# One step of a gMLP and forgetting-attention decoder: the output projection split by tokens, the phase order changed, and the last projection begun in the last attention phase

## The chip, the cores and the metric

The kernel runs on one core of one Trainium2 chip. Its time is the device time of one execution in microseconds (us): 1952.99 us, the median of three runs (1952.47 to 1953.95). The engines are TensorE (PE), VectorE (DVE), ScalarE (ACT), GpSimd (POOL) and SyncE (SP, which only issues DMAs here; POOL issues DMAs too). Each runs its own list of instructions in order, and they wait for each other by semaphores.

## The reference

One prompt of 1024 tokens and eight decode sequences of one token each (8 tokens of the batch, 1032 in all) go through two layers of width 1024. Cut to what is computed:

```python
# layer 0: chunked gMLP                      # layer 1: forgetting attention, 16 heads of 64
p  = (x*(1+scale)+shift) @ w_in + b_in       k, v, logf = shared_kv(x1)          # from layer 0's output
u, v, z = gelu(p_u), gelu(p_v), p_z          q, z = split((x1*(1+scale)+shift) @ w_in + b_in)
y  = u * (causal_mix(layer_norm(v)) + b_s) * silu(z)
y  = y @ w_out + b_out                       logits = q.k/8 + c_q - c_k, causal;  o = softmax(logits) @ v
x1 = layer_norm(alpha*x + (1+gate)*y)        x2 = layer_norm(alpha*x1 + (1+gate)*((o*silu(z)) @ w_out + b_out))
```

For the decode tokens, attention goes over a paged cache: 8 sequences with 4 pages each of 128 positions, found by a page table. The result holds the prompt's and the decode tokens' outputs, k, v, log-forget values and the normalised v of the decode tokens.

## The kernel before, in words

Activations lie with the feature on the partition and the tokens along the row. Every product in full precision is three matmuls (`three`, L1598 to L1600): each operand is split into a high part and a low rest, and low x high, high x low and high x high are added in one bank. The weights come in units of 128 x 8 x 128 numbers (512 KB): SP loads one of two `raw` slots, ACT makes the high part (`hi`, L619), DVE the low part (`lo`, L983), PE uses it and counts it off in `hl_used`, which frees the slot.

The order of the work is written out by hand in the list of each engine. The stages, with the times at which they run in the profile:

- To 690 us: v, z and u of layer 0. Then y is split into parts, in pieces.
- 690.65 to 878.24: the output projection of layer 0, `block_out`: 8 blocks of 128 features, each two units, 8 k-steps a unit, each in three thirds of 344 tokens. The result of a block is scaled by ACT (`fg`) and joined with x by DVE into `rT` (`r_ready`).
- To 949: layer norm, in eight tiles of 128 tokens, ring by ring: PE transposes a tile (`ln_forward`), DVE makes its statistics, ACT normalises it (`xhat`), PE transposes it back (`ln_backward`), ACT and DVE apply gain and bias (`x1f`), ACT makes `x_hi`, POOL `x_lo`. `decode_in` does the decode tokens' part of it on DVE beside the ring. Then PE makes the forget values (the f unit, in two halves of 512 tokens), and steps for the first pair of heads.
- 949 to 1732: attention, in eight phases of two heads each. A phase has `peak` (the maxima, whose inputs are KA and QA, the high and low parts of keys and queries), `scores`, DVE's `exponents`, ACT's probabilities, POOL's `p_low`, and `values`. Between these PE makes the `step`s of the next two heads: four weight units with 16 triples each, for k, q, v and z. Their results are taken out of the banks by ACT and, for z, by DVE (`z_evac`, L1283); `kq_low` (L1302) and `v_lo` (L1291) make low parts on DVE. Phases 1 to 6 are one loop. The last has no steps. In the end of a phase `gate_o` multiplies the attention's result with the gate, `invert` (L1386) makes the reciprocals of the softmax sums and `divide_o` applies them, for each half of the tokens.
- From 1732: y2 is split (`y2_high` on ACT, `y2_low` on DVE, L1309), then the last projection, 8 blocks of two halves with 8 triples each in two banks, with DVE joining each half into `r2T`. Beside it DVE computes the decode scores: for each page a product with the query (`score`, L1325) and a reduction (L1328), 32 of each; 8 pairs are put before the projection. POOL loads each set of four pages and four small forget pages (`load_set`, `load_f`, L559, L566) and the query row (`load_q`, L574) into two slots.
- From 1847.57: the decode attention's end and the last layer norm, which the change leaves as they are.

## Time and profile before

| | |
|---|---|
| median of three runs | 1952.99 us |
| profiled execution, its own time | 1950.93 us |
| its span, first to last instruction | 1949.5 us |
| mean granted clock of TensorE (1.00 is 2.4 GHz) | 0.955 |
| PE busy | 1790.8 us, 92% |
| DVE busy | 982.9 us, 50% |
| ACT busy | 654.7 us, 34% |
| POOL busy | 405.1 us, 21% |

A busy share is of the whole span; a stage can have another limit than the span as a whole. In the rows further down, a time is microseconds from the span's start. What stands in square brackets at a row's end is how long the engine had stood idle before it, and which instruction of which engine it waited for. Matmuls are pipelined, so that the distance between two starts, not the duration, is the rate. The numbers of matmuls in a window (x...) may fall short by a few per cent.

### The profile page before, as it was taken

What the parts mean: (1) busy time and instruction counts of PE and PEld (TensorE: products, weight loads), DVE (VectorE), ACT (ScalarE), POOL (GpSimd) and SP (SyncE); (2) the same over time, 40 slices, a digit from 0 to 9 for tenths busy, and PEclk for the clock granted to TensorE, in tenths of its full rate; (3) what the DMA queues carried; (4) which work ended last, traced back from release to release, by engine and by line L of the source; (5) the groups of instructions that cost most, each with busy time, mean ns of one, the idle gap of its engine ahead of it and who ended that gap; (6) DMA issues with size and microseconds to landing.
All of it is one profiled execution on the core that took longest, in us unless ns stands there. A gap on an engine that the chain in (4) does not pass through costs nothing.

```text
span 1949.5 us, 28116 instructions
## 1 busy us (share of the span) xinstructions
PE 1790.8 (92%) x10256; PEld 1554.4 (80%) x10256; DVE 982.9 (50%) x1462; ACT 654.7 (34%) x1006; POOL 405.1 (21%) x424
## 2 busy tenths in 40 slices
PE   5999989999999989995899999999998989679898
PEld 3999989999999979994787777777786867457643
DVE  6433354444444461117335555564646465689752
ACT  5311222222222261115335353535353536242220
POOL 0000011111011000003304241515151424354120
PEclk9999989999999999997899999999999999689998
DMA  7111022122222212211321111111202021328590
GB/s 316 44 43 43 32 87 85 67 75 86 75 86 68 73 65 67 75 44 54 100 66 65 52 69 54 54 54 54 75 33 75 32 75 44 121 96 304 170 413 37
DMA packets 46733, 172.03 MB, mean 88 GB/s; under 512 B 6138, under 2 KB 6778, under 8 KB 45394
## 3 DMA queue, kind: packets, MB, share of 16 engines
q1 hardware_dynamic: 29346, 111.91, 16.8%
q0 software_dynamic: 17328, 59.33, 8.6%
q8 instruction: 37, 0.61, 0.1%
q14 instruction: 22, 0.18, 0.0%
HBM read 145.68 MB, written 17.15 MB: 84 GB/s over the span
## 4 chain that ended last, share of the span: by engine, by line
PE 76%; DVE 12%; ACT 5%; issue 4%; POOL 1%; DMA 1%; DVEq 0%; SPq 0%; ACTq 0%; POOLq 0%
PE bank L1598 18%; PE bank L1600 18%; PE bank L1599 18%; PE bank L2031 3%; PE bank L1769 2%; PE bank L1828 2%; PE bank L1706 2%; PE bank L1879 2%; POOL p_lo L515 1%; PE bank L1858 1%; PE bank L1859 1%; PE bank L1881 1%; PE bank L1880 1%; DVE pages L1325 1%; ACT parg L872 1%
## 5 line engine op out<-in xcount | busy, mean ns | idle before, releaser
L1598 PE MATMUL bank<-h_hi,w_lo 128*128 128x344 f32 x1152 | 372.7, 323 | 0.8 <-DVE w_lo L983 0.5
L1599 PE MATMUL bank<-h_lo,w_hi 128*128 128x344 f32 x1152 | 367.6, 319 | 0.0
L1600 PE MATMUL bank<-h_hi,w_hi 128*128 128x344 f32 x1152 | 367.3, 319 | 0.0
L1598 PE MATMUL bank<-x_hi,w_lo 128*128 128x512 f32 x528 | 226.5, 429 | 26.1 <-DVE y2T L1283 25.6
L515 POOL TENSOR_TENSOR p_lo<-parg,p_hi 128x512 fp32r<-128x512 f32 (+1 forms) x192 | 204.0, 1077 | 211.6 <-ACT p_hi L874 209.7
L1598 PEld LDWEIGHTS bank<-h_hi,w_lo 128*128 128x128 f32 x1152 | 216.8, 188 | 1.9 <-DVE w_lo L983 0.7
L1599 PEld LDWEIGHTS bank<-h_lo,w_hi 128*128 128x128 f32 x1152 | 216.7, 188 | 0.5 <-issue 0.5
L1600 PEld LDWEIGHTS bank<-h_hi,w_hi 128*128 128x128 f32 x1152 | 216.5, 188 | 0.0
L1600 PE MATMUL bank<-x_hi,w_hi 128*128 128x512 f32 x528 | 212.7, 403 | 0.0
L1599 PE MATMUL bank<-x_lo,w_hi 128*128 128x512 f32 x528 | 212.3, 402 | 0.0
L1368 DVE SCALAR_TENSOR_TENSOR parg<-bank,cph,mb 128x512 f32<-128x512 f32 (+1 forms) x192 | 109.3, 608 | 174.4 <-PE bank L1861 128.5
L1598 PE MATMUL bank<-y_hi,w_lo 128*128 128x344 f32 (+1 forms) x512 | 175.7, 343 | 14.9 <-DVE y_lo L1309 7.7
L1599 PE MATMUL bank<-y_lo,w_hi 128*128 128x344 f32 (+1 forms) x512 | 173.7, 339 | 0.0
L1600 PE MATMUL bank<-y_hi,w_hi 128*128 128x344 f32 (+1 forms) x512 | 173.6, 339 | 0.0
L983 DVE TENSOR_TENSOR w_lo<-raw,w_hi 128x1024 fp32r<-128x1024 f32 x89 | 128.1, 1440 | 63.6 <-ACT w_hi L619 63.4
L872 ACT ACTIVATE parg<-parg 128x512 f32<-128x512 f32 (+1 forms) x192 | 98.9, 515 | 159.5 <-DVE parg L1368 159.5
L454 POOL TENSOR_TENSOR vcur<-V,vr 128x1024 f32<-128x1024 f32 x16 | 30.4, 1900 | 545.5 <-PE bank L1706 335.3
L1598 PEld LDWEIGHTS bank<-x_hi,w_lo 128*128 128x128 f32 x528 | 104.8, 198 | 43.1 <-DVE y2T L1283 26.2
L1342 DVE CUSTOM_DVE_ANT_0 bank<-bank,ckb 128x256 f32<-128x256 f32 (+7 forms) x128 | 95.1, 778 | 66.0 <-PE bank L1829 65.5
L1600 PEld LDWEIGHTS bank<-x_hi,w_hi 128*128 128x128 f32 x528 | 102.7, 195 | 23.7
L1599 PEld LDWEIGHTS bank<-x_lo,w_hi 128*128 128x128 f32 x528 | 103.9, 197 | 16.1
L1598 PEld LDWEIGHTS bank<-y_hi,w_lo 128*128 128x128 f32 x512 | 97.2, 190 | 24.3 <-issue 15.1
(303 smaller groups left out, 3026.8 us busy)
## 6 DMA issues: line engine op xcount, KB each, us to landing
raw<-units SPq DMA_DIRECT2D x105, 512.0 KB, 3.3
ada_ring<-w_ada SPq DMA_DIRECT2D x32, 512.0 KB, 3.2
pages<-cache_k POOLq DMA_DIRECT2D x32, 512.0 KB, 5.5
pages<-cache_v POOLq DMA_DIRECT2D x32, 512.0 KB, 11.3
ada_first<-w_ada SPq DMA_DIRECT2D x8, 1024.0 KB, 12.0
ckb<-scr_c POOLq DMA_DIRECT2D x16, 512.0 KB, 4.4
KX<-KA SPq DMA_DIRECT2D x32, 256.0 KB, 4.0
xb<-x_t SPq DMA_DIRECT2D x8, 512.0 KB, 4.2
```

The source lines that it names most:

```text
L515: g.tensor_tensor(p_lo[:, r, off:HALF], parg[:, r, off:HALF], p_hi[:, r, off:HALF].bitcast(F32), ALU.subtract).then_inc(S("p_ready"), 1)
L872: A(parg[:, r, off:HALF], parg[:, r, off:HALF], ACT.Exp, scale=SCALE).then_inc(S("p_exp"), 1)
L983: v.tensor_tensor(w_lo[:, slot, :, :], raw[:, slot, :, :], w_hi[:, slot, :, :].bitcast(F32), ALU.subtract)\
L1342: v.tensor_tensor_reduce(out=out, in0=out, in1=ckb[:, h, 0:(qt + 1) * P], scale=-1.0, scalar=3e38, op0=ALU.add, op1=ALU.min, accum_out=nmi ...
L1368: v.scalar_tensor_tensor(parg[:, r, off:HALF], ps[1 + slot][:, h, off:HALF], cph[:, h, kt:kt + 1], mb[:, h, off:HALF], ALU.add, ALU.add).t ...
L1598: mm(out, lhs_lo, rhs_hi, start=first, stop=False)
L1599: mm(out, lhs_hi, rhs_lo, start=False, stop=False)
L1600: return mm(out, lhs_hi, rhs_hi, start=False, stop=last)
L1706: last = mm(pair(3)[:, t * P:(t + 1) * P], vcur[:, t, :], rhs, start=True, stop=True)
L1769: last = mm(out, raw[:, slot, k, :], src[:, k, :], start=(k == 0), stop=(k == KB - 1))
L1828: mm(out[:, ks], QA[:, h, qs], KA[:, h, ks], start=True, stop=ks.stop < (qt + 1) * P)
L2031: last = mm(bank(6 + h), PZ[:, p, b, :], pages[:, s, p, h * 512:(h + 1) * 512], start=(b == 0 and p == 0), stop=False)
```

## The change

1. The output projection runs over the tokens in two passes: first tokens 0 to 639 (`TE`), in two parts of 320, then tokens 640 to 1031 in one part of 392. The weights are fetched and split a second time for the second pass (units `U_AGAIN` and on). The layer norm's transposes of tiles 0 to 4 stand between units of the second pass (`FORWARD_AT`, `BACK_AT`), tiles 5 to 7 behind it, mixed with the first half of the f unit. The forward transposes use one pair of banks in place of two, and the decode part (`decode_in`, `sample_sums(2)`) stands behind the second half of the f unit.
2. At a phase's end DVE takes the z bank out after the KA lows instead of at the very end; ACT's tanh is moved likewise. PE's last steps stand before the last `values`. The second half's sums have their own place (`rc`), and their reciprocals and the division stand behind the next phase's first peaks.
3. In the last phase ACT and POOL split y2's first six blocks, DVE the last two; PE makes 12 triples of the last projection between its other work, and after it the rest of block 0 and nearly all of block 1. Four banks are used instead of two.
4. Of every set of pages from the third on, the products of pages 1 and 3 are made by POOL, 12 of the 32; DVE keeps all reductions.

Several buffers lie in other places for it, which changes no instruction. The core of the diff:

```diff
-U_V, U_ZU, U_OUT, U_F, U_B, U_FA = 0, WB, 3 * WB, 4 * WB, 4 * WB + 1, 4 * WB + 1 + 4 * KB
+U_V, U_ZU, U_OUT, U_F, U_B, U_FA = 0, WB, 3 * WB, 5 * WB, 5 * WB + 1, 5 * WB + 1 + 4 * KB
...
+U_AGAIN = 4 * WB
+TE = 5 * P
...
+        def ln_pair(t, n0):
+
+            return 1 if n0 == 0 else t % 2
...
+        def by_pool(b, p):
+
+            return b >= 2 and p % 2 == 1
...
+        def out_parts(bb):
+
+            if bb < KB:
+                return [(bank(2 * (bb % 2) + t)[:, 0:TE // 2], t * TE // 2, (t + 1) * TE // 2) for t in range(2)]
+            return [(bank(bb % 2)[:, 0:TA - TE], TE, TA)]
...
+        FORWARD_AT = {0: 0, 2: 1, 5: 2, 8: 3, 11: 4}
+        BACK_AT = {2: 0, 5: 1, 8: 2, 11: 3, 14: 4}
...
+                c0, c1 = (0, TE) if bb < KB else (TE, T)
+                sp.dma_start(xb[:, bb % 2, c0:c1], x_t[:, bb % KB, c0:c1]).then_inc(S(f"xb_in{bb % 2}"), 16)
...
+            def product(b, p):
+
+                if p == 1:
+                    pool.wait_ge(S(f"pages_in{b % 2}"), 16 * NP * (b // 2 + 1))
+                    pool.wait_ge(S(f"qb_in{b % 2}"), 16 * (b // 2 + 1))
+                g.tensor_tensor(pages[:, b % 2, p, :], pages[:, b % 2, p, :], qbs[b % 2][:, :], ALU.mult)\
+                    .then_inc(S("qk_pool"), 1)
...
             load_set(cache_k, 0, 0)
+            y2_low(0)
+            y2_low(1)
             pool.wait_ge(S("tok_ready"), 1)
             pool.dma_start(scr_q, qtok1[:, :]).then_inc(S("scr_q"), 16)
             load_set(cache_k, 1, 1)
+            y2_low(2)
+            y2_low(3)
             pool.wait_ge(S("scr_q"), 16)
             pool.wait_ge(S("zs_done"), 4 * KB)
             pool.wait_ge(S("v_out"), 16 * KB)
             pool.wait_ge(S("k_out"), 16 * KB)
             pool.wait_ge(S("vt_done"), KB)
+            y2_low(4)
+            y2_low(5)
             p_low(KB - 1, 0)
             pool.wait_ge(S("nl_ready"), 16 * KB)
             load_q(0, 0)
...
-            with pool.Fori(1, NS // 2) as i:
-                for s in range(2):
-                    load_q(2 * i + s, s)
-                    pool.wait_ge(S("pages_used"), 2 * i + s - 1)
-                    load_set(cache_k, 2 * i + s, s)
-                    load_f(2 * i + s)
+            for b in range(2, NS):
+                load_q(b, b % 2)
+                pool.wait_ge(S("pages_used"), b - 1)
+                load_set(cache_k, b, b % 2)
+                load_f(b)
+                product(b, 1)
+                product(b, 3)
...
+                else:
+                    for k in range(KB - 2):
+                        y2_high(k)
...
+                else:
+                    hi(U_FA + 1, (U_FA + 1) % 2, (U_FA + 1) // 2 + 1, "mm", 12 * KB)
+                    y2_high(KB - 2)
...
                 if more:
-                    kq_high(j + 1)
-                take_sums(j, 1)
-                if more:
+                    kq_high(j + 1, 0)
+                    z_tanh(j + 1, 1)
+                    kq_high(j + 1, 1)
                     v_hi(j + 1)
-                    z_tanh(j + 1, 1)
+                take_sums(j, 1, more)
...
-            for t in range(TT):
-                layer_norm_stats(t, 0)
-                if t == 2:
-                    split_lo(0, 0)
-                if t >= 1:
-                    x1_back(t - 1)
-                if t == 1:
-                    decode_in()
-            x1_back(TT - 1)
+            for bb in range(2 * KB):
+                for s in range(2):
+                    n = 2 * (bb - KB) + s
+                    u = U_OUT + 2 * bb + s + 1
+                    if u > U_OUT + 2:
+                        lo(u, u % 2)
+                    if n - 1 in BACK_AT:
+                        x1_back(BACK_AT[n - 1])
+                    if n - 1 in FORWARD_AT:
+                        layer_norm_stats(FORWARD_AT[n - 1], 0)
...
+            dve.wait_ge(S("r_ready"), 2 * KB)
+            layer_norm_stats(5, 0)
+            layer_norm_stats(6, 0)
+            x1_back(5)
+            layer_norm_stats(7, 0)
+            split_lo(0, 0)
+            x1_back(6)
+            x1_back(7)
+            decode_in()
...
+                if by_pool(b, p):
+                    dve.wait_ge(S("qk_pool"), 2 * (b - 2) + (p + 1) // 2)
+                else:
+                    v.tensor_tensor(pages[:, b % 2, p, :], pages[:, b % 2, p, :], qbs[b % 2][:, :], ALU.mult)\
+                        .then_inc(S("qk_prod"), 1)
+                    dve.wait_ge(S("qk_prod"), n + 1 if b < 2 else 2 * NP + 2 * (b - 2) + p // 2 + 1)
...
-            kq_low(0)
+            kq_low(0, 0)
             z_evac(0, 0)
+            kq_low(0, 1)
             v_lo(0)
             z_evac(0, 1)
...
             def phase(j, more):
-                if not isinstance(j, int) or j > 0:
-                    invert(j - 1, 1, 0)
-                    invert(j - 1, 1, 1)
-                    divide_o(j - 1, 1)
+                later = not isinstance(j, int) or j > 0
...
+                if later:
+                    invert(j - 1, 1, 0)
...
+                if later:
+                    invert(j - 1, 1, 1)
                 exponents(j, 3)
+                if later:
+                    divide_o(j - 1, 1)
...
+                    lo(U_FA + 1, (U_FA + 1) % 2)
...
+                    y2_low(KB - 2)
...
                 if more:
-                    kq_low(j + 1)
+                    kq_low(j + 1, 0)
+                    z_evac(j + 1, 1)
+                    kq_low(j + 1, 1)
                 gate_o(j, 1)
                 if more:
                     v_lo(j + 1)
-                    z_evac(j + 1, 1)
...
+            gates(1, "fa_b_out")
...
+            y2_low(KB - 1)
...
+                if 1 <= b < KB - 1:
                     lo(U_FA + b + 1, (U_FA + b + 1) % 2)
...
+            def unit_out(bb, s):
+
+                u = U_OUT + 2 * bb + s
+                pe.wait_ge(S("lo_ready"), u + 1)
+                for k in range(s * KB, (s + 1) * KB):
+                    if bb == 0:
+                        pe.wait_ge(S("y_split"), k // 2 + 1)
+                        wait(pe, S("y_split_odd"), (k + 1) // 2)
+                    for out, c0, c1 in out_parts(bb):
+                        last = three(out, w_hi[:, s, k % KB, :], w_lo[:, s, k % KB, :], y_hi[:, k, c0:c1], y_lo[:, k, c0:c1],
+                                     k == 0, k == WB - 1)
+                last.then_inc(S("hl_used"), 1)
...
+                for s in range(2):
+                    unit_out(bb, s)
+                    n = 2 * (bb - KB) + s
+                    if n in BACK_AT:
+                        ln_backward(BACK_AT[n])
+                    if n in FORWARD_AT:
+                        ln_forward(FORWARD_AT[n], rT, 0)
...
+            ln_forward(5, rT, 0)
             pe.wait_ge(S("lo_ready"), U_F + 1)
-            for half in range(2):
-                pe.wait_ge(S("x1_ready"), TT // 2 * (half + 1))
-                for k in range(KB):
-                    last = token_step(bank(half), 0, half, k)
+            pe.wait_ge(S("x1_ready"), TT // 2)
+            for k in range(KB // 2):
+                token_step(bank(0), 0, 0, k)
+            ln_forward(6, rT, 0)
+            ln_backward(5)
+            for k in range(KB // 2, KB):
+                token_step(bank(0), 0, 0, k)
+            ln_forward(7, rT, 0)
+            ln_backward(6)
+            ln_backward(7)
+            pe.wait_ge(S("x1_ready"), TT)
+            for k in range(KB):
+                last = token_step(bank(1), 0, 1, k)
             last.then_inc(S("hl_used"), 1)
+            sample_sums(2)
             pe.wait_ge(S("s_in"), 1)
...
+            def fa_step(b, half, k):
...
+                    if b == 1:
+                        pe.wait_ge(S("arg_ready"), 24 * KB)
+                if k == 0 and b >= 2:
+                    pe.wait_ge(S("fg2_ready"), 2 * b + half - 3)
+                if b == 0 and half == 0:
+                    pe.wait_ge(S("y2_split"), k + 1) if k < KB - 2 else pe.wait_ge(S("y2_last"), k - KB + 3)
+                last = three(fa_bank(b, half), w_hi[:, slot, k, :], w_lo[:, slot, k, :],
+                             y2_hi[:, k, cs], y2_lo[:, k, cs], k == 0, k == KB - 1)
+                if k == KB - 1:
+                    last.then_inc(S("fa_mm"), 1)
...
+                def early(n):
+                    if not more:
+                        fa_step(0, n % 2, n // 2)
...
                 steps(14, 17)
+                early(0)
                 peak(j, 5)
                 steps(17, 20)
...
-                steps(61, 62)
+                steps(61, 64)
                 values(j, 11)
                 if more:
                     transpose_vt(j + 1)
-                steps(62, 64)
...
+            for half in range(2):
+                fa_step(0, half, KB - 2)
+            for half in range(2):
+                for k in range(KB - 1):
+                    fa_step(1, half, k)
...
+                    for k in range(KB - 1 if b < 2 else 0, KB):
+                        fa_step(b, half, k)
```
The order of the instructions on three engines, at three places. First PE at the end of the projection: `y_hi` with weights is the projection, `rT` and `xhat` the layer norm's transposes. Before, then after (a place in the middle of the second pass):

```order
L1598 MATMUL bank<-y_hi,w_lo 128x344
L1599 MATMUL bank<-y_lo,w_hi 128x344
L1600 MATMUL bank<-y_hi,w_hi 128x344
L1744 MATMUL bank<-ident,rT 128x128 [waits r_ready]
L1744 MATMUL bank<-ident,rT 128x128 x15
L1753 MATMUL bank<-ident,xhat 128x128 [waits ln_hat]
```

```order
L1671 MATMUL bank<-y_hi,w_hi 128x392
L1804 MATMUL bank<-ident,xhat 128x128 [waits ln_hat]
L1804 MATMUL bank<-ident,xhat 128x128 x7
L1797 MATMUL bank<-ident,rT 128x128 [waits ln_hat]
L1797 MATMUL bank<-ident,rT 128x128 x7
L1669 MATMUL bank<-y_hi,w_lo 128x392 [waits lo_ready]
```

The transposes of five tiles now stand between units of matmuls with 392 columns, and the unit behind them waits for the low part of its weights.

Next DVE at the end of a phase: `KA` and `QA` lows, the z evacuation into `y2T` (L1283, after it L1345), the gating of `y2T` by the bank, the low part of v (`Vst`). Before, then after:

```order
L1302 TENSOR_TENSOR KA<-kf,KA 64x1024 [waits kq_hi] x2
L1302 TENSOR_TENSOR QA<-qf,QA 64x1024 [waits kq_hi] x2
L1377 TENSOR_TENSOR y2T<-bank,y2T 64x512 [waits pv_done,zs_done]
L1378 TENSOR_TENSOR y2T<-bank,y2T 64x512
L1291 TENSOR_TENSOR Vst<-bank,Vst 128x8x2x64 [waits v_hi]
L1283 TENSOR_SCALAR y2T<-bank,kqvzS 128x512 [waits z_th2]
L1285 SCALAR_TENSOR_TENSOR y2T<-zth,y2T 128x512 [waits zs_done]
L1480 UNCONDITIONAL_BRANCH
L1480 ISA
L1386 RECIPROCAL parg<-parg 128x256 [waits o_sums]
```

```order
L1364 TENSOR_TENSOR KA<-kf,KA 64x1024 [waits kq_hi] x2
L1345 TENSOR_SCALAR y2T<-bank,kqvzS 128x512 [waits z_th2]
L1347 SCALAR_TENSOR_TENSOR y2T<-zth,y2T 128x512 [waits zs_done]
L1364 TENSOR_TENSOR QA<-qf,QA 64x1024 [waits kq_hi] x2
L1439 TENSOR_TENSOR y2T<-bank,y2T 64x512 [waits pv_done,zs_done]
L1440 TENSOR_TENSOR y2T<-bank,y2T 64x512
L1353 TENSOR_TENSOR Vst<-bank,Vst 128x8x2x64 [waits v_hi]
L1551 UNCONDITIONAL_BRANCH
L1551 ISA
L1417 ISA [waits arg_ready]
```

The z evacuation moved from last to second, v's low part to the end, and the reciprocals away from the next phase's start.

Last POOL in the loop over page sets: `fpg` are forget pages, `qb` the query row, `pages` the key pages. Before, then after:

```order
L566 DMA fpg<-cache_f 128x16
L574 ISA [waits qk_prod]
L574 DMA qb_122<-scr_q 128x1024
L558 ISA [waits pages_used]
L558 TENSOR_LOAD ptab
```

```order
L587 DMA fpg<-cache_f 128x16
L602 TENSOR_TENSOR pages<-pages,qb_120 128x1024 [waits qb_in0,pages_in0]
L602 TENSOR_TENSOR pages<-pages,qb_120 128x1024
L595 DMA qb_121<-scr_q 128x1024 [waits qk_prod]
L579 TENSOR_LOAD ptab [waits pages_used]
```

Two products stand between a set's last load and the next set's first, and the first of them waits until the set has landed.

## Rows read from the trace of the kernel before

**Rows 1.** Page, chain that ended last, share of the span by engine
```profile
PE 76%; DVE 12%; ACT 5%; issue 4%; POOL 1%; DMA 1%; DVEq 0%; SPq 0%; ACTq 0%; POOLq 0%
```

**Rows 2.** Windows: start:end us, length; busy PE, PEld, DVE, ACT, POOL; clock; DMA
```profile
690.65:878.24 187.59, 183.77 (x1152) 181.72 (x1152) 51.49 (x57) 49.61 (x60) 0.00 (x0) 0.99 0.19 65
...
878.50:949.00 70.50, 41.22 (x196) 35.95 (x196) 45.02 (x105) 35.09 (x62) 26.09 (x16) 0.73 0.21 62
...
1657.00:1732.00 75.00, 53.55 (x207) 36.48 (x206) 54.84 (x85) 27.41 (x53) 31.43 (x35) 0.75 0.25 79
...
1739.63:1847.57 107.94, 98.99 (x446) 78.82 (x446) 95.45 (x96) 21.91 (x26) 33.15 (x61) 0.98 0.67 225
```

**Rows 3.** Timeline, PE, projection: start us, us, engine, line, operation, idle before
```profile
718.10 0.40 PE L1598 MATMUL bank<-y_hi,w_lo 128*128 128x344 f32 x1 [0.60 <-ACT y_hi L707]
...
719.90 0.32 PE L1600 MATMUL bank<-y_hi,w_hi 128*128 128x344 f32 x1
...
727.42 0.32 PE L1600 MATMUL bank<-y_hi,w_hi 128*128 128x344 f32 x1
```

**Rows 4.** Groups by line, PE, 878.5 to 945 us: busy us, mean ns, idle
```profile
L1753 PE MATMUL bank<-ident,xhat 128*128 128x128 f32 x64 | 13.9, 389 | 21.8 <-ACT xhat L743 21.8
```

**Rows 5.** Timeline, all engines, layer norm to the first decode step
```profile
884.76 0.16 DVE L1203 SCALAR_TENSOR_TENSOR lnm<-lmv,lr 128x1 f32<-128x1 f32 x1
...
889.67 0.59 PE L1672 MATMUL bank<-red,ones 128*128 128x8 f32 x2 [2.36 <-DVE red L1081]
...
894.27 0.23 DVE L1230 TENSOR_TENSOR hS<-hS,mT 128x64 f32<-128x64 f32 x1
...
895.51 2.35 POOL L472 TENSOR_TENSOR x_lo<-x1f,x_hi 128x1024 fp32r<-128x1024 f32 x1
...
913.59 1.06 ACT L763 ACTIVATE x_hi<-x1f 128x1024 fp32r<-128x1024 f32 x1
...
914.97 2.36 DVE L1203 SCALAR_TENSOR_TENSOR lnm<-lmv,lr 128x1 f32<-128x1 f32 x1
...
937.60 2.40 POOL L472 TENSOR_TENSOR x_lo<-x1f,x_hi 128x1024 fp32r<-128x1024 f32 x1
...
949.11 1.09 PE L1769 MATMUL bank<-x1S,raw 128*128 128x9 f32 x6 [1.62 <-DVE fp L1247]
```

**Rows 6.** Waits of PE, 1000 to 1657 us: us, times, longest us
```profile
PE bank L1598 <- DVE y2T L1283: 25.6, 7, 4.2
```

**Rows 7.** Timeline, DVE and PE, boundary between phases 5 and 6
```profile
1558.31 2.47 DVE L1302 TENSOR_TENSOR KA<-kf,KA 64x1024 fp32r<-64x1024 f32 x2 [2.15 <-ACT KA L850]
...
1566.67 0.80 PE L1598 MATMUL bank<-x_hi,w_lo 128*128 128x512 f32 x1 [4.24 <-DVE y2T L1283]
...
1571.18 0.39 PE L1600 MATMUL bank<-x_hi,w_hi 128*128 128x512 f32 x1
...
1572.56 0.39 PE L1600 MATMUL bank<-x_hi,w_hi 128*128 128x512 f32 x1
...
1573.07 0.36 PE L1828 MATMUL bank<-KA,QA 128*128 128x256 f32 x1
```

**Rows 8.** Timeline, PE, POOL and DVE, last projection
```profile
1739.63 0.77 PE L1598 MATMUL bank<-y_hi,w_lo 128*128 128x512 f32 x1 [7.48 <-DVE y_lo L1309]
...
1752.08 0.54 POOL L574 DMA_DIRECT2D qb<-scr_q  x1 [0.16 <-issue]
...
1757.19 0.54 POOL L559 DMA_DIRECT2D pages<-cache_k  x1 [0.69 <-issue]
...
1761.96 0.55 POOL L566 DMA_DIRECT2D fpg<-cache_f  x1 [0.63 <-issue]
...
1765.74 1.21 DVE L1325 TENSOR_TENSOR pages<-pages,qb 128x1024 f32<-128x1024 f32 x1
...
1766.99 1.22 DVE L1328 TENSOR_REDUCE scol<-pages 128x16 f32<-128x1024 f32 x1
```

**Rows 9.** DMA issues, 1752 to 1815 us: KB each, median us to landing
```profile
pages<-cache_k POOLq DMA_DIRECT2D x20, 512.0 KB, 5.5
```

333 lines of the change are left out of this document (162 added, 171 removed).

## The prediction

> **What bounds the kernel now.** I read the chain that ended last first: TensorE (PE) holds 76% of it, VectorE (DVE) 12% [rows 1]. So nearly every microsecond in which PE has no matmul is paid, and the question for each edit is which PE wait it shortens and which it makes. The busy shares by stage say where those waits lie [rows 2]. In the output projection (690.65 to 878.24) PE is full and the clock is 0.99; nothing is to be had but by removing matmuls. In the layer norm behind it (878.5 to 949) PE is busy 41 of 70.5 us at clock 0.73. In the last attention phase (1657 to 1732) it is busy 53.6 of 75 at 0.75. In the last projection (1739.63 to 1847.57) PE shows 99.0 of 107.9, but DVE shows 95.5 and is the tighter of the two: a weight block is 48 matmuls of 512 columns, 11.0 us at the 0.23 us that one takes at full clock ((1572.56 − 1571.18)/6 [rows 7]), and eight make 88, while each of the eight took 13.5 on average. In between, phases 0 to 6 lose 25.6 us in seven waits of up to 4.2 us, all for the same DVE instruction, the evacuation of the z bank on line 1283 [rows 6].
>
> The sum below is made against the profiled execution, 1950.93 us (span 1949.5); the median of the three runs is 2.06 higher, and I add that at the end.
>
> **Part A, token-split projection and the first layer norm.** Matmul count and columns stay: 1152 x 344 = 768 x 320 + 384 x 392. But the first block is fed by the split of y, whose last piece lets k = 15 start at 718.10 whatever the width [rows 3]; the matmuls behind it do not shrink alike. A 344-column matmul takes (727.42 − 719.90)/48 = 0.157 us [rows 3]; scaled by columns 0.146 for 320 and 0.179 for 392. Before: 9 + 7 x 144 = 1017 x 0.157 = 159, to 877.5. After: 6 + 7 x 96 = 678 x 0.146 = 99, to 817; second pass 384 x 0.179 = 68.6, to 885.5. So 8 us are lost in the hidden part. Ten groups of eight transposes move into the second pass: a group cost 13.9/8 = 1.7 us in the slow-clocked gap [rows 4]; PE is busy here, so I take 1.0, together 10. Weights: a unit now lasts 4.3 us instead of 11.3, and its split is 1.06 on ScalarE (ACT; as x_hi [rows 5]) and 1.21 on DVE (as the product of line 1325, also 128x1024 [rows 8]), 2.3 that hide under 4.3. Queued in order behind them on ACT and DVE is the layer norm's work for one tile; in six places I charge about 1 us of PE waiting, 5.7. If that cover is gone it is the full ring of a tile, priced in rival 3. The second fetch, 8 MB on SP's queue, adds to a DMA share of 0.19 in that stage [rows 2]; I cost it at nothing. The second pass ends at 901.
>
> Three tiles are left instead of eight. Of before: statistics of the first tile ready 6.7 us after the pass (884.76 + 0.16 − 878.24), then one tile per (937.60 − 895.51)/7 = 6.0 [rows 5]. So 6.7, its normalisation about 1.2, two more tiles 12.0, and the last one's way back (transposes 1.7, copies about 1.5, x_hi 1.06, x_lo 2.40): 26, to 927. Bounds: 24 if a tile is nearer 5, 31 if the first takes until its x_lo as before (895.51 + 2.35 − 878.24 = 19.6) and two more follow. Half 1 of the f unit then starts cold. After a wait the first nine matmuls run at 0.43 (1566.67 to 1571.18 [rows 7], a clock at its lower level), so 9 x 0.43 + 15 x 0.23 = 7.3, to 934.3. The decode-input chain, which lay beside the layer norm, stands now behind half 1: from the sums at 889.67 to 894.50, 4.8 us [rows 5], to 939.1. Then the f columns and their evacuation as before, 949.11 − (940.0 + 5.5) = 3.6: the first decode step starts at 943 instead of 949.11. **Part A −6**, ends −12 and +5.
>
> **Part B, six phase boundaries.** At the one before phase 6 the KA lows end at 1558.31 + 2.47 = 1560.8; the z evacuation now stands right behind them and frees the bank 0.7 later, at 1561.5 (half of the 1.2 of a 1024-wide operation [rows 7]). PE stood ready at 1566.67 − 4.24 = 1562.4. So the wait goes, and with it the cold start: 18 matmuls from 1562.4 at 0.23 end at 1566.5. What is late next is v_lo, on which the second peak waits: it is pushed behind the evacuation, and since the same DVE operations stand in another order, it ends where the evacuation's second operation did, 1566.6 + 0.7 = 1567.3. The second peak starts at 1567.4 instead of 1573.07 [rows 7]: 5.7, six times 34. The boundary into the last phase gives nothing, since no steps follow there. The reciprocals and the division, moved behind the first peaks, lie on DVE, busy 55 of 75 even in the fullest phase [rows 2]; without that cover they cost up to 4 us a phase. **Part B −33**, ends −10 and −37.
>
> **Part C, last phase.** Twelve triples of the last projection, 36 matmuls, are put into PE's waits there, 21 us long in all [rows 2]. At 0.43 they are 15.5 us, at 0.23 8.3. Where PE waited they cost nothing, elsewhere all; I take one in six exposed, 2.6. DVE gets one weight split and one y2 split more, 2.4, in the stretch where it feeds PE. The six y2 splits on GpSimd (POOL) stand where it waits. **Part C +5**, ends 0 and +15.
>
> **Part D, last projection.** y2's split (a wait of 7.48 before it) and the first block's work are gone, so it could become PE-bound. What binds is new: POOL multiplies two of each set's four pages in the same loop that loads the next set. One turn, from the trace: qb issued at 1752.08, the last page at 1757.19, the last forget page done at 1762.5 [rows 8]; the pages landed 5.5 after issue, 1762.7 [rows 9]; then two products, each like POOL's x_lo of 128x1024, 2.40 [rows 5]: 15.4 us a turn, plus what they lose beside DVE. That loss shows in the layer norm: the same one-column operation of line 1203 took 0.16 alone and 2.36 beside POOL's 2.35 us x_lo [rows 5]. I take half a DVE operation per product, C = 16.5; ends 15.2 and 20.2, where each product waits or runs for two. Before there was no such chain: the loads of the next set ran beside DVE's products. The loop starts some 8.5 us behind the last values (1739.63 − 7.48 = 1732.15), after eight forget-page issues at 1.2. Set 6 is multiplied after five turns. Behind it on DVE, in order, stand a reduction (1.22), and two copies for the decode tokens (2.6), for which PE waits before block 6 (0.5); then block 6 (11.0), transposes (2.4), block 7 (11.0) and its residual (1.7). 8.5 + 5C + 30.4 stands against 1847.57 − 1732.15 = 115.4, so the part is 5C − 76.5: **+6**, ends −0.5 and +24.5. DVE itself has no more than 24 reductions, 12 products, 6 splits and 16 residuals, under 65 us, and does not bind.
>
> A rule for this pair stands in the Trainium skill, "SBUF — State Buffer", section "Who interferes with whom": an instruction of VectorE that takes two inputs from SBUF contends with one of GpSimd that reads SBUF, whoever comes first locks the shared port, and a reduction never contends. The 0.16 against 2.36 above agrees with it. By it the two products of DVE and the split that fall in a turn would each be able to hold a product of POOL, up to C = 20.2; the reductions would not; without it C is 15.4 and the part +0.5.
>
> **Sum.** −6 − 33 + 5 + 6 = −28: 1922.9 profiled, **1925** as a median. Its own range is 1909 to 1941: part A by 7 either way, B by 8, C by 5, D by 8, not all at once.
>
> **Rivals.**
> 1. *The lock is paid in full, C = 20.2.* Part D +24.5, total −9.5: 1943.5. For it: DVE has two-input work in most of a turn. Against: its reductions, half of the time, are free of it. Chance 0.12.
> 2. *The boundary's wait moves instead of going.* v_lo needs ACT's v_hi, which is queued behind one more tanh and the second pair of key-and-query copies, and the transposes of v, which PE now makes after two more steps. If v_lo ends at 1571.3 the second peak starts 1.7 earlier, not 5.7: part B −10, total −5 (rounded): 1948. Chance 0.08.
> 3. *The second pass starves.* Each of the six layer-norm places costs a whole ring of 6.0 instead of 0.95: +30, total +2: 1955. It decides from about 4 us a place. Against: the split needs 2.3 of a unit's 4.3. Chance 0.05.
> 4. *Slower: POOL's loop sets the last projection.* From C = 22.9 the whole is over 0.2% slower (−34 + 5C − 76.5 > 3.9). It takes the lock in full and pages that land in 11 instead of 5.5, since the loads share the queues with the weights (DMA share 0.67 there [rows 2]): 1757.19 + 11 + 2 x 4.8 − 1752.08 = 25.7, total +18: 1971. For it: POOL has no second set in flight. Against: 5.5 was measured under that same load. Chance 0.08.
>
> My forecast has 0.67. A measurement of this kernel can tell 0.2%, 3.9 us, from no change. Faster: the forecast, most of rival 1 and half of rival 2, 0.81; within 0.2%: half of rival 2 and most of rival 3, 0.09; slower: rival 4 and the rest, 0.10. The range, 1906 to 1949, holds the forecast's own but a little, and rivals 1 and half of 2.
>
> **What would show it.** A: layer norm's ten transposes between matmuls of 392 columns, the second pass ending near 901, and the first decode step near 943. B: no wait for the z evacuation in phases 1 to 6, and the second peak 5 to 6 us behind the columns matmul, a phase of about 88 us instead of 93. C: the last values 5 us later relative to the phase's start. D: on POOL a turn of 16 to 17 us, PE waiting for the weight split behind a score and before block 6 for the token copies. It would be wrong by B if the second peak waits long for v_lo, by A if PE waits for weights over 2 us a unit, by D if a turn is under 15 or over 20.

## The result, and the profile after

The changed kernel takes 1939.76 us in the median of four runs (1938.27 to 1943.70), against 1952.73 of the kernel before in the same series: a ratio of 0.9936, 95% interval 0.9919 to 0.9954. It is faster by 13 us; I had forecast 28 (1925). The measured time lies in the range that I gave and on the side that I gave; the gain is well short of the forecast.

The profiled execution of the changed kernel has a span of 1936.7, against 1949.5, 12.8 less. It splits at five marks: the first decode step, the first peak of phase 0, the first peak of phase 7, the first gating of the last phase's result, and the last residual.

| stretch | before | after | difference | forecast |
|---|---|---|---|---|
| A: to the first decode step | 949.1 | 945.0 | −4.1 | −6 |
| first step to the first peak | 64.0 | 67.3 | +3.3 | 0 |
| B: first peak of phase 0 to that of phase 7 | 643.4 | 607.0 | −36.4 | −33 |
| C: last phase, first peak to gating | 75.8 | 78.8 | +2.9 | +5 |
| D: gating to the end of the last residual | 115.2 | 137.1 | +21.9 | +6 |
| behind it | 101.9 | 101.5 | −0.4 | 0 |

So three parts came out about as worked out, and part D took 16 us more than I gave it. The rows for it. First the page's chain that ended last, by engine, and the windows of the stages (columns as in [rows 2]):

```profile
PE 73%; DVE 9%; issue 7%; ACT 5%; POOL 3%; DMA 2%; POOLq 1%; DVEq 0%; ACTq 0%; SPq 0%
```

```profile
690.65:900.30 209.65, 195.53 (x1232) 191.41 (x1232) 94.72 (x131) 86.85 (x113) 14.35 (x10) 0.99 0.32 108
...
900.30:945.00 44.70, 24.77 (x118) 20.39 (x117) 24.48 (x56) 14.69 (x25) 11.90 (x7) 0.78 0.17 51
...
1619.32:1698.08 78.76, 58.87 (x245) 41.23 (x246) 59.82 (x89) 34.01 (x61) 44.27 (x38) 0.83 0.23 70
...
1698.08:1835.17 137.09, 97.38 (x410) 76.67 (x409) 86.44 (x82) 21.38 (x26) 72.54 (x81) 0.84 0.53 194
```

The last two stretches before the change, C and D of the table:

```profile
1656.51:1732.33 75.82, 54.19 (x208) 36.97 (x208) 55.33 (x86) 27.94 (x55) 31.84 (x35) 0.75 0.25 80
1732.33:1847.57 115.24, 98.99 (x446) 78.85 (x446) 102.60 (x105) 29.16 (x34) 36.60 (x68) 0.95 0.66 225
```

PE's share of the chain fell from 76% [rows 1] to 73%, and POOL's rose from 1% to 3%. In the last window POOL is busy 72.5 us, where [rows 2] had 33; DVE is no longer near full, 86 of 137 against 95 of 108; the DMA share fell from 0.67 to 0.53. An engine that was the bound has become free, and no other one is full: the mark of a chain that goes back and forth between engines. The first window also shows what A rests on: the DMA share went from 0.19 to 0.32 for the second fetch, PE stayed nearly full (195.5 of 209.7 us), and POOL works in it now.

Second, what PE waited for from 680 to 1930 us: in total, times, longest.

```profile
PE bank L1669 <- DVE w_lo L1040: 30.0, 8, 14.5
...
PE bank L1964 <- DVE ktok L1375: 11.8, 1, 11.8
...
PE bank L1906 <- DVE Vst L1353: 8.4, 7, 1.7
...
PE bank L1906 <- DVE QA L1364: 4.8, 1, 4.8
...
PE bank L1669 <- DVE y2T L1345: 1.0, 1, 1.0
```

The wait for y2T, 25.6 us in seven before [rows 6], is one of 1.0 now. The low part of v, named as the next to be late, takes 8.4 in seven. At the start of the last phase PE waits 4.8 for the low part of the queries (QA), which stands behind the z evacuation now (before: 2.6). New are 30.0 for the low part of weights, of which 4.4 fall in the second pass and 25.5 in the last projection, 14.5 at once (before: 1.9 there), and 11.8 for a copy of decode tokens, there too (before: 3.3).

Third, the marks of part A, on PE:

```profile
717.93 0.39 PE L1669 MATMUL bank<-y_hi,w_lo 128*128 128x320 f32 x1 [1.18 <-ACT y_hi L748]
...
900.05 0.34 PE L1671 MATMUL bank<-y_hi,w_hi 128*128 128x392 f32 x1
...
927.54 0.80 PE L1669 MATMUL bank<-x_hi,w_lo 128*128 128x512 f32 x1 [6.45 <-POOL x_lo L493]
...
944.99 3.58 PE L1836 MATMUL bank<-x1S,raw 128*128 128x9 f32 x16 [1.62 <-DVE fp L1309]
```

The last piece of y is used at 717.93 as before at 718.10 [rows 3]; the second pass ends at 900.4 (901 was worked out), the second half of the f unit starts at 927.5 (927), the first step at 945.0 (943).

Fourth, the first peaks of phases 0 and 6, before and then after, and the second peak of phase 6, which answers to the last row of [rows 7]:

```profile
1013.14 0.22 PE L1828 MATMUL bank<-KA,QA 128*128 128x128 f32 x1
...
1572.79 0.22 PE L1828 MATMUL bank<-KA,QA 128*128 128x128 f32 x1
```

```profile
1012.33 0.22 PE L1906 MATMUL bank<-KA,QA 128*128 128x128 f32 x1
...
1533.17 0.22 PE L1906 MATMUL bank<-KA,QA 128*128 128x128 f32 x1
...
1534.79 0.38 PE L1906 MATMUL bank<-KA,QA 128*128 128x256 f32 x1 [1.14 <-DVE Vst L1353]
```

Six phases take (1533.17 − 1012.33)/6 = 86.8 us each; before it was (1572.79 − 1013.14)/6 = 93.3. The second peak waits 1.1 us for v's low part (Vst) and then runs: the new wait is where it was expected, and short.

Fifth, POOL in the decode loop: the query row of the first turn, then one turn and the start of the next. Where x is over 1 several instructions stand in one row:

```profile
1706.13 0.54 POOL L595 DMA_DIRECT2D qb<-scr_q  x1
...
1716.44 5.68 POOL L602 TENSOR_TENSOR pages<-pages,qb 128x1024 f32<-128x1024 f32 x2 [0.36 <-DMA pages<-cache_k]
...
1722.07 0.58 POOL L595 DMA_DIRECT2D qb<-scr_q  x1
...
1722.65 2.12 POOL L580 DMA_DIRECT2D pages<-cache_k  x4
...
1724.76 2.16 POOL L587 DMA_DIRECT2D fpg<-cache_f  x4
...
1734.68 5.79 POOL L602 TENSOR_TENSOR pages<-pages,qb 128x1024 f32<-128x1024 f32 x2 [7.76 <-DMA pages<-cache_k]
...
1740.42 0.58 POOL L595 DMA_DIRECT2D qb<-scr_q  x1
```

Two products (L602, 5.68 us), a query row (qb), four pages, four forget pages, all issued within 4.8 us; then POOL stands for 7.76 us until the pages have landed, and multiplies for 5.79. From product to product it is 18.24 us. The six pairs start at 1716.44, 1734.68, 1753.60, 1771.94, 1791.13 and 1807.18, 18.1 us apart on average. The first turn is another one: its loads went out one by one, and from its query row (1706.13) to its first product it is 10.3 us; in the next turn it is 12.6 (1722.07 to 1734.68). The DMA engines show the other half of it (the last two columns are their busy share and GB/s):

```profile
1728.00:1731.00 3.00, 3.00 (x9) 2.33 (x8) 0.00 (x0) 0.00 (x0) 0.00 (x0) 0.50 1.03 415
...
1734.70:1740.40 5.70, 5.61 (x25) 4.32 (x23) 4.63 (x4) 0.78 (x1) 5.70 (x2) 1.00 0.00 0
```

While the set comes in they are full, 415 GB/s; while POOL multiplies they carry nothing. The turn is load, then multiply, then load. And what answers to [rows 9], the pages of this turn from issue to landing:

```profile
pages<-cache_k POOLq DMA_DIRECT2D x4, 512.0 KB, 9.2
```

9.2 us in the median, where it was 5.5.

Sixth, who waits for it: the first rows are DVE's gating and its last residual, the marks of part D, the others PE's waits at block 2 and before block 6.

```profile
1698.08 0.68 DVE L1439 TENSOR_TENSOR y2T<-bank,y2T 64x512 f32<-64x512 f32 x1 [2.82 <-PE bank L1959]
...
1834.48 0.69 DVE L1593 SCALAR_TENSOR_TENSOR r2T<-xb,fg 128x512 f32<-128x512 f32 x1 [1.57 <-ACT fg L1012]
...
1727.37 0.80 PE L1669 MATMUL bank<-y_hi,w_lo 128*128 128x512 f32 x1 [14.55 <-DVE w_lo L1040]
...
1804.90 3.58 PE L1964 MATMUL bank<-ident,kqvzS 128*8 128x128 f32 x16 [11.84 <-DVE ktok L1375]
```

### The profile page after: what moved, and what is told of

Read it like the earlier page. It is cut to its first block, busy times and chain, and to the rows that moved or that the text cites. A ratio compares the mean times of both kernels' runs of the same rounds, so it can differ in the third digit from the quotient of the medians.

```text
span 1936.7 us, 28187 instructions
## 1 busy us (share of the span) xinstructions
PE 1779.3 (92%) x10256; PEld 1544.7 (80%) x10256; DVE 994.4 (51%) x1468; ACT 670.4 (35%) x1022; POOL 454.5 (23%) x441
## 4 chain that ended last, share of the span: by engine, by line
PE 73%; DVE 9%; issue 7%; ACT 5%; POOL 3%; DMA 2%; POOLq 1%; DVEq 0%; ACTq 0%; SPq 0%
PE bank L1669 17%; PE bank L1670 17%; PE bank L1671 17%; PE bank L2140 3%; PE bank L1836 2%; PE bank L1906 2%; PE bank L1773 2%; PE bank L1957 1%; PE bank L1936 1%; PE bank L1937 1%; POOL p_lo L536 1%; PE bank L1958 1%; PE bank L1959 1%; ACT parg L925 1%; DVE parg L1430 1%
## 5 line engine op out<-in xcount | busy, mean ns | idle before, releaser
L1669 PE MATMUL bank<-y_hi,w_lo 128*128 128x320 f32 (+2 forms) x512 | 181.3, 354 | 41.8 <-DVE w_lo L1040 30.0
L1040 DVE TENSOR_TENSOR w_lo<-raw,w_hi 128x1024 fp32r<-128x1024 f32 x105 | 150.8, 1436 | 59.3 <-ACT w_hi L660 58.0
L1670 PE MATMUL bank<-y_lo,w_hi 128*128 128x320 f32 (+2 forms) x512 | 177.0, 346 | 0.0
L1671 PE MATMUL bank<-y_hi,w_hi 128*128 128x320 f32 (+2 forms) x512 | 176.6, 345 | 0.0
L475 POOL TENSOR_TENSOR vcur<-V,vr 128x1024 f32<-128x1024 f32 x16 | 30.4, 1897 | 545.7 <-PE bank L1773 335.4
L660 ACT ACTIVATE w_hi<-raw 128x1024 fp32r<-128x1024 f32 x105 | 111.2, 1059 | 84.8 <-PE bank L1671 47.5
## 6 DMA issues: line engine op xcount, KB each, us to landing
ada_first<-w_ada SPq DMA_DIRECT2D x8, 1024.0 KB, 11.9
```

The costliest lines, as they stand in the source:

```text
L660: A(w_hi[:, slot, :, :], raw[:, slot, :, :], ACT.Copy).then_inc(S("hi_ready"), 1)
L1040: v.tensor_tensor(w_lo[:, slot, :, :], raw[:, slot, :, :], w_hi[:, slot, :, :].bitcast(F32), ALU.subtract)\
L1669: mm(out, lhs_lo, rhs_hi, start=first, stop=False)
L1670: mm(out, lhs_hi, rhs_lo, start=False, stop=False)
L1671: return mm(out, lhs_hi, rhs_hi, start=False, stop=last)
```

## The experiments

Times are medians, ratios those to the kernel before in the same series; the changed kernel's is 0.9936. "Part D" is the stretch from the gating to the end of the last residual in the profile of each: 115.2 before, 137.1 in the changed kernel.

**All products on DVE (d_dve).**

```diff
         def by_pool(b, p):
-            return b >= 2 and p % 2 == 1
+            return False
...
                 load_f(b)
-                product(b, 1)
-                product(b, 3)
```

> The changed kernel, but DVE makes all 32 decode products again; POOL only loads. Theory 1 (the loop on POOL is serial: it loads a set, waits until it has landed, multiplies, and only then asks for the next, so that the DMA queues stand empty while it multiplies): a turn of the loop falls from 18.2 us to DVE's own 12, the last residual r2T ends near 1807 instead of 1835, and the time is about 1911. Rival 2 (the page loads themselves have become slow, 12 us from the first issue to the last landing, because the set, the query rows and the weights go out in one burst): a turn stays near 12.3 + what DVE needs for the first score, about 15, and the time is about 1925.

Measured: 1917.24 us, ratio 0.9812 (0.9796 to 0.9829). Part D is 112.1 us, 25 less than in the changed kernel. From POOL's list, the loads of the fifth set to the query row of the seventh:

```profile
1728.17 0.55 POOL L580 DMA_DIRECT2D pages<-cache_k  x1 [1.36 <-issue]
...
1737.90 0.55 POOL L594 DMA_DIRECT2D qb<-scr_q  x1 [1.24 <-DVE pages L1385]
...
1740.06 0.55 POOL L580 DMA_DIRECT2D pages<-cache_k  x1 [1.61 <-issue]
...
1749.79 0.55 POOL L594 DMA_DIRECT2D qb<-scr_q  x1 [0.95 <-DVE pages L1385]
```

```profile
1720.00:1740.00 20.00, 11.84 (x45) 9.68 (x46) 19.76 (x20) 2.62 (x3) 8.72 (x16) 0.71 0.94 348
```

A turn is 11.9 us (1737.90 to 1749.79), and what POOL waits for is DVE's product, as before the change. DVE is busy 19.8 of 20 us, the DMA share is 0.94: the loads of the next set lie beside the products again. Theory 1 gave 1911, rival 2 1925; the time lies between them, the turn is that of theory 1 and the end, 1810.5 instead of 1807, nearly so. PE's long wait at block 2 is still there (15.1), so it does not come from POOL's loop; what is gone are the waits of 5.4 and 5.0 at the two blocks behind it and 8.5 of the 11.8 before block 6. Twelve products on POOL cost the kernel some 22 us.

**One product on POOL instead of two (d_one).** `by_pool` returns true for page 3 alone, and POOL makes that one product.

> The changed kernel with one product of a set on POOL (page 3) in place of two. Theory 1 (a turn of POOL's loop is the sum of issuing, landing and multiplying, nothing of it beside the rest): a turn loses one product, 2.9 us, from 18.2 to 15.3; the last residual comes some 15 us earlier than in the changed kernel, time about 1925. Rival 2 (a turn is bound by the loads, the products lie beside them): a turn stays above 17, time within 4 us of 1939.

Measured: 1932.19 us, ratio 0.9906 (0.9885 to 0.9927); part D 129.3. POOL's products in two turns:

```profile
1733.52 3.44 POOL L602 TENSOR_TENSOR pages<-pages,qb 128x1024 f32<-128x1024 f32 x1 [6.08 <-DMA pages<-cache_k]
...
1749.46 3.44 POOL L602 TENSOR_TENSOR pages<-pages,qb 128x1024 f32<-128x1024 f32 x1 [5.82 <-DMA pages<-cache_k]
```

The turn is 15.9 us, 2.3 less than with two products; one product alone takes 3.4, two took 5.8, so 2.4 was to be saved, and not the 2.9 that I wrote. The sum holds (0.6 for the query row, 12 for the load, 3.4), rival 2 does not. The time fell by 8 and not by 15: counted from the gating, the loop came to the end of set 6's product 13.9 us earlier, and 6.1 of that were lost behind it (44.0 us from there to the end of the last residual, against 37.9). DVE, which has the other product again, reached the token copies' end 10.6 us behind set 6's product instead of 7.6; the other 3 us are PE's last two blocks, and why they took longer was not tried.

**The next load ahead of the products (d_ahead).**

```diff
                 load_f(b)
-                product(b, 1)
-                product(b, 3)
+                if b > 2:
+                    product(b - 1, 1)
+                    product(b - 1, 3)
+            product(NS - 1, 1)
+            product(NS - 1, 3)
```

> The changed kernel with POOL's 12 products, but the loads of set b+1 are issued before the products of set b. Theory 1 (serial loop): the load lands behind the products, a turn is the larger of the load's 12.3 us and POOL's 4.9 + 5.8 = 10.7, so 12 to 13, and the time about 1911 to 1915. Rival 3 (POOL moves nothing while it multiplies: its DMA queue stands still during a product, or the products themselves, 5.8 us a turn in place of 2.4 on DVE, are the price): a turn stays at 17 to 18 and the time within 4 us of 1939.

Measured: 1956.72 us, ratio 1.0009 (0.9999 to 1.0019): 17 us slower than the changed kernel, what neither theory gave. Part D is 151.4. One turn of POOL:

```profile
1736.66 0.59 POOL L595 DMA_DIRECT2D qb<-scr_q  x1 [1.99 <-DVE pages L1391]
...
1739.95 0.54 POOL L580 DMA_DIRECT2D pages<-cache_k  x1 [2.70 <-issue]
...
1748.46 4.75 POOL L602 TENSOR_TENSOR pages<-pages,qb 128x1024 f32<-128x1024 f32 x2
...
1755.21 0.59 POOL L595 DMA_DIRECT2D qb<-scr_q  x1 [1.99 <-DVE pages L1391]
```

The turn is 18.6, and no wait for a landing is in it: the pages land 5.6 us after issue, by about the start of the products. But from the query row to the first product it is 11.8 us now: POOL reads the page table ahead of each of the eight loads, 1.13 us from one to the next. In the changed kernel the same eight went out in 4.3, right behind a product. Then come 4.75 for two products, and 1.99 until DVE has reduced one page of the set, joined a residual and made its own product of the next page (L1391), since the next query row may not overwrite the old one before. The 2.7 ahead of the first load is of the same kind: there are two slots for the sets, the load goes into that of the set just multiplied, and DVE has to reduce its last two pages first. So the load came off the chain, and POOL's own issuing and the way to DVE and back went on it; and each set is multiplied a turn later than before, by which DVE waits for POOL's pages (43.6 us in five waits). My theory had the chain right (it is serial) and the remedy wrong: a product on POOL was in the way of the loads in both places that were tried. In d_dve the issuing of one set, from the query row to the last forget page, takes 10.9 of the turn's 11.9 us (1737.90 to 1748.8), so there is no room in it for two products. The 4.75 is 2.4 for a product when no product of DVE runs ahead of it; in the changed kernel, where one does, a pair took 5.7 to 5.8 in the first four turns.

**The old order at the phase's end (b_order).**

```diff
-                    kq_low(j + 1, 0)
-                    z_evac(j + 1, 1)
-                    kq_low(j + 1, 1)
+                    kq_low(j + 1, 0)
+                    kq_low(j + 1, 1)
                 gate_o(j, 1)
                 if more:
                     v_lo(j + 1)
+                    z_evac(j + 1, 1)
```

ACT's tanh is moved in the same way.

> The changed kernel with the old order at a phase's end alone: the z evacuation behind the low part of v on DVE, the tanh behind the high part of v on ACT; reciprocals, division and PE's steps stay where the change put them. Theory 1 (the whole gain of a phase, 6.5 us, is the wait for the z bank and the cold start behind it): wait of 4.2 and a clock at its lower level return at six boundaries, plus 34 to 39, about 1976. Rival (part of it comes from the moved reciprocals or from the steps ahead of the last values): plus 20 to 28, about 1963.

Measured: 1972.72 us, ratio 1.0090 (1.0073 to 1.0106), 30 us by the ratios over the changed kernel, and 34.8 by the spans of the two profiles. PE's waits from 1000 to 1657 us and the first peaks of phases 0 and 6:

```profile
PE bank L1669 <- DVE y2T L1345: 30.4, 7, 4.9
```

```profile
1013.02 0.22 PE L1906 MATMUL bank<-KA,QA 128*128 128x128 f32 x1
...
1568.91 0.22 PE L1906 MATMUL bank<-KA,QA 128*128 128x128 f32 x1
```

The wait for y2T is back, 30.4 in seven. A phase takes (1568.91 − 1013.02)/6 = 92.6, 5.8 more than in the changed kernel: the price of wait and cold start that part B had (5.7). Before it was 93.3; the other 0.6 of the 6.5 gained per phase is not from this order, and I have not tried whether it is from the moved reciprocals or from PE's steps.

**No early triples (c_late).** `early(n)` does nothing, and PE makes block 0 behind the phase.

> The changed kernel without the 12 early triples: PE makes block 0 behind the last phase. Theory 1 (the early triples take PE's time in the last phase, 2.9 us, and give nothing back, since PE waits 14.5 us for block 2's weights behind the decode loop): the time falls by 1 to 3, about 1937. Rival (they shorten the last projection by their own 8 us): about 1947.

Measured: 1938.60 us, ratio 0.9916 (0.9899 to 0.9933), no difference to the changed kernel. But the reason given fails: the last phase is longer without them.

```profile
1621.74:1702.72 80.98, 59.71 (x209) 41.00 (x210) 60.83 (x88) 33.98 (x61) 45.08 (x38) 0.65 0.24 68
```

81.0 us at a granted clock of 0.65, against 78.8 at 0.83 with them, and 75.8 at 0.75 before the change (means between the two levels, 0.5 and 1). So without the triples the phase is not 2.9 us shorter. By how much they shorten it is not shown: in the nine profiles that have them this phase takes 78.7 to 80.5 us, at clocks of 0.77 to 0.85, though its code is the same in most of them (80.4 in a_tail and in best). c_late has the longest phase and the lowest clock of the ten, by 0.5 us and by 0.12, and it is one profile. Part D is 134.6 here, 2.5 shorter, though it has the 12 triples in it: PE waits there anyway. What makes the last phase 3 us longer than before was not tried; the splits on DVE, ACT and POOL that were moved into it are candidates.

**Layer norm behind the second pass (a_tail).** `FORWARD_AT` and `BACK_AT` are empty, and the ring of tiles 0 to 4 stands in front of tile 5.

> The changed kernel with all eight tiles of the first layer norm behind the second pass instead of five between its units. Theory (the gain of part A is that five tiles lie beside matmuls; outside, a tile costs a ring of 6.0 us): the second pass ends about 13 us earlier, near 888, the first decode step comes 5 x 6.0 − 13 = 17 us later, near 962, time about 1957. Rival (the in-order layer norm starves the second pass of weights, so that taking it out gives back as much as it costs): first step near 945, time within 4 us of 1939.

Measured: 1963.47 us, ratio 1.0055 (1.0038 to 1.0072). PE, one turn of the ring and the first step:

```profile
910.63 1.97 PE L1805 MATMUL bank<-ident,rT 128*128 128x128 f32 x8 [2.82 <-ACT xhat L771]
...
917.10 1.97 PE L1805 MATMUL bank<-ident,rT 128*128 128x128 f32 x8 [2.80 <-ACT xhat L771]
...
963.39 3.58 PE L1844 MATMUL bank<-x1S,raw 128*128 128x9 f32 x16 [1.62 <-DVE fp L1317]
```

The second pass ends at 886.8, a tile takes 6.5 us, and the first step comes at 963.4, 18.4 later than in the changed kernel (17 expected). What part A gains is the five tiles beside matmuls; without them the rest of its edits (two passes, one pair of banks for the transposes, the decode part at the end) brings the first step 14 us later than before the change. The profile is 24.2 us longer than the changed kernel's and not 18.4: phases 5 to 7 and part D take 5.7 more in it, which was not explained.

**Weight splits earlier (best)**, on top of all products on DVE: `lo` of block 2 behind the first residual, of the others behind the second residual of the block before.

> The changed kernel with all products on DVE (as d_dve), and the weight splits of the last projection moved ahead of the scores: block 2's right behind the first residual, the others behind the residual of the half before. Theory (with POOL's loop gone PE waits 15.1 us for block 2's weights only because their split stands behind four scores on DVE): that wait falls to about 3, and the last residual comes 8 to 12 us earlier, time about 1907. Rival (DVE is the bound from 1716 to 1800 whatever the order): PE's wait moves to the blocks behind, time 1914 to 1918.

Measured: 1919.59 us, ratio 0.9830 (0.9814 to 0.9847), the same as d_dve. PE's wait at block 2 fell from 15.1 to 1.7, as the theory had it, and a wait of 9.0 came up at block 3 (10.7 in all, against 15.2); part D is 113.8 against 112.1. The rival was right, the wait moved to the block behind.

**Token copies earlier (best2)**, on top of d_dve.

```diff
+                    if n == 10:
+                        tok(2, qtok, 2)
+                        tok(3, ktok, 3)
                     for m in range(2 if n in (0, 1, 2, 3, 4, 5, 6, 8, 10) else 1 if n < 15 else 0):
                         score(taken)
                         taken += 1
-                    if n == 10:
-                        tok(2, qtok, 2)
-                        tok(3, ktok, 3)
```

> As d_dve (all products on DVE, old place of the weight splits), with the two token copies for which PE waits before block 6 moved ahead of the two scores that stood before them. Theory (behind block 5 the end of the last projection is PE's chain, block 6, transposes, block 7, and its start hangs on these copies, 3.3 us of PE waiting in d_dve): the last residual 3 us earlier, time about 1914. Rival (DVE's list as a whole is the bound, whatever stands first): within 1 us of d_dve, 1917.

Measured: 1914.09 us, ratio 0.9787 (0.9768 to 0.9807). Part D is 108.7, 3.4 shorter than in d_dve, and the wait of 3.3 for the copies is gone; the last residual:

```profile
1806.21 0.69 DVE L1590 SCALAR_TENSOR_TENSOR r2T<-xb,fg 128x512 f32<-128x512 f32 x1 [0.31 <-ACT fg L1009]
```

As the theory had it, in this profile. In the times it is 3 us with intervals that overlap, and the profile is of the fastest of five runs (1910.09 to 1915.93), so the wait that went is shown and the gain in time is not.

**The last set's products on POOL (best3)**, on top of best2, behind POOL's last load, so that no load stands behind them.

> As best2, with the products of pages 1 and 3 of the last set alone on POOL, behind its last load. Theory (POOL's products cost only where a load stands behind them): 2.4 us of DVE work go at no price, time 1911 to 1914. Rival (beside DVE a POOL product of 2.9 us is later than DVE's own of 1.2, and the scores wait for it): same as best2 or 2 us later.

Measured: 1913.79 us, ratio 0.9781 (0.9758 to 0.9804), the same as best2; part D is 112.6 in its profile, longer than best2's 108.7 with the copies in the same place, and the wait for the copies is absent here too. No gain is shown, and the run does not tell theory and rival apart.

The best version is then the changed kernel without products on POOL: 1917 us, and 1914 with the copies earlier, 1.9 and 2.1% faster than the kernel before; the two are not told apart.

## Why the prediction was right or wrong

**Part A** was right in each mark to 2 us. a_tail, which has no layer norm in the second pass, ends it at 886.8, where I had 885.5 for the matmuls alone; with it the pass ends at 900.4. That is 13.6 for the ten groups of transposes and the waits for weights, where I gave 15.7, and 4.4 of it are those waits (5.7). The three tiles behind the pass held too (927.5 for 927). The first decode step came 4.1 earlier instead of 6, and 3.3 of that were lost again up to the first peak: there PE waits 1.0 for the z bank (the last of the rows on PE's waits), and the granted clock is 0.92 from 991 to 1012.3, against 1.00 in the same stretch before. My sum had no term for that boundary.

**Part B** was right: the wait went, v's low part came next and costs 1.1, a phase gains 6.5 where I had 5.7 (six times that is 34; the sum took 33). b_order shows 5.8 of it as the z order. The boundary into the last phase, which was to give nothing, cost 2.4: phase 6 went from 83.7 to 86.2 us, with the longer wait for QA, and is 83.3 in b_order; so six phases brought 38.8 and the whole part 36.4. Rival 2 is refuted by the same rows.

**Part C** has the right size, +2.9 for +5, by luck: I charged the early triples 2.6, and c_late shows no such cost, the phase being no shorter without them. Where the 2.9 comes from is open.

**Part D** is the step that failed. The mechanism stood there (POOL's loop loads, waits, multiplies, and binds), with a price of 5C − 76.5 at C = 16.5; what was mis-sized is C, and the tail behind it. The 21.9 lies inside the ends that I gave for the part, and the turn between my signs of being wrong (15 and 20), but outside the 16 to 17 that I named.

- C is 18.1 on average. I took the landing from [rows 9], 5.5 us after issue, and let it run beside the issuing of the forget pages, 10.4 us from the query row to the last of them [rows 8]. Both numbers belong to a loop in which the loads went out one by one, and in the one turn of the changed kernel that is still so, the first, the sum held: 10.3 to the first product where I had 10.6. Behind a product all nine went out in 4.8 us, together with two transfers of SP. The 3.7 MB alone take 8.9 us at 415 GB/s, and from the first page's issue to the last landing it was 12. The issuing became 5.6 shorter, but the landing more than took it back: 12.6 to the first product. Against rival 4 I had argued that 5.5 was measured under that same load; the load was the same, the spacing was not. How much of the 12 is due to the spacing and how much to SP's transfers in the same burst was not tried. The two products took 5.8, what I had with half a DVE operation each (5.9). Five turns of 18.1 instead of 16.5 make 8.2 us.
- Behind set 6's products I counted 30.4 us; it was 1835.17 − 1797.28 = 37.9. DVE still had the end of a split, a residual, a product and two reductions to do before the token copies (7.6 instead of 3.8 to their end), and PE, idle for 11.8, began at the lower clock (0.50 from 1804.9 to 1808.5), with the token matmuls at 3.6 where I had 0.5; before the change they took 1.8 at 1.00.

Together 15.7 of the 15.9 us that were missing. Rival 1 (a lock paid in full, C = 20.2, 1943.5) and rival 4 had the right variable; the time lies between forecast and rival 1. What the two engines take from each other stands in DVE's rows beside POOL's pair of 1734.68, and in d_ahead, where four products of POOL stand in a row:

```profile
1734.63 1.22 DVE L1388 TENSOR_TENSOR pages<-pages,qb 128x1024 f32<-128x1024 f32 x1 [6.71 <-DMA pages<-cache_k]
...
1738.14 1.22 DVE L1391 TENSOR_REDUCE scol<-pages 128x16 f32<-128x1024 f32 x1 [1.04 <-POOL pages L602]
1739.28 1.74 DVE L1593 SCALAR_TENSOR_TENSOR r2T<-xb,fg 128x512 f32<-128x512 f32 x1
```

```profile
1806.37 9.24 POOL L602 TENSOR_TENSOR pages<-pages,qb 128x1024 f32<-128x1024 f32 x4
...
1809.89 6.80 DVE L1043 TENSOR_TENSOR w_lo<-raw,w_hi 128x1024 fp32r<-128x1024 f32 x1
```

DVE's product begins 0.05 us ahead of POOL's first, which is done only at 1738.1, after 3.4 us; the second takes 2.4. So in the first four turns POOL waits for one DVE product in full and for nothing else, 1 us a turn (the last two pairs, beside a residual and a split of DVE, took 6.15 and 6.75): half an operation for each of two products, as I had it, was the right sum for another reason. DVE waits in its turn: the residual at 1739.28 takes 1.74 instead of 0.68 and ends behind POOL's second product, and in d_ahead a split of 1.22 takes 6.80, to 1.1 us behind the last of the four products. The rule on the shared port in the Trainium skill ("SBUF — State Buffer", "Who interferes with whom") agrees in that the two exclude each other, and the reductions run freely; that whoever comes first has the port does not hold for that split, which two products passed that start behind it. The larger error, the landing, has nothing to do with it: from 1728 to 1731, while the pages come in, neither DVE nor POOL is busy.

Where the gain went, then: parts A to C brought 34 us up to the last phase's end, and the loop on POOL gave 22 of them back. It was to relieve DVE, and DVE was relieved (busy 86 of 137 us); the path had moved to POOL, and d_dve gets the 22 back by leaving DVE the work.

## What to carry to other kernels

An engine that issues the loads is not idle because its busy share is low: what is put between two loads stops the next transfer for as long, so work moved there is priced by the whole turn (issue, landing, work). To issue the next load first was no remedy here, with two slots and an issuing that fills most of a turn by itself. A landing time belongs to the spacing of the issues under which it was measured; when issues move together, bytes over the full rate are the least that it can be (here 8.9 of 12). And of a removed wait, the engine that comes next should be looked up by name, as was done for v's low part, since there the forecast held to a microsecond a phase.

## What was not expected of the hardware

POOL's issue of a page, with the reading of its number from the table, takes 1.13 to 1.2 us, but 0.53 where it stands right behind a product of POOL's own (the rows at 1722.65 and 1724.76 against those of d_ahead). In the trace the readings for these loads lie beside the product: the first begins at 1735.15, while the product of 1734.68 runs. Behind d_one's single, shorter product only the first loads are so close, and the last three of each set are about 1.1 apart again. And more matmuls need not lengthen a stage: the last phase was no longer with the twelve triples in it (78.7 to 80.5 us at granted clocks of 0.77 to 0.85) than without them (81.0 at 0.65).
